# Value products that hold the values and stream two heads' probabilities, in a two-layer backbone with four token mixers

## The chip, the cores and the metric

One Trainium2 chip; the program runs on one of its cores. The metric is the device time of one execution in microseconds. The engines are TensorE (PE, with weight loads as PEld), VectorE (DVE), ScalarE (ACT), GpSimd (POOL) and SyncE (SP), each with its own queue of instructions; they meet at semaphores. PSUM has 8 banks of 512 fp32 columns, named here bank 0 to 7.

## The reference

Two layers (`DEPTH = 2`) over 128 context tokens and 512 latent tokens, width 1024. Each layer norms and modulates its input, projects it to all the mixers' inputs in one product, runs four token mixers of width 256 (retention; windowed attention with a sink; differential attention; multi-head latent attention, MLA), projects each mixer's output to 1024, merges the four with sigmoid gates, and ends with an output projection and a gated MLP. Context tokens see themselves, latent tokens see the latent tokens and the cached 128 context tokens. What matters here is the end of the three attentions, which all have 4 heads of 64 value columns:

```
window:        p = softmax(q k / 8 + mask, with sink logit);          o = p v
differential:  o = softmax(q1 k1) v - lam * softmax(q2 k2) v
               o = rmsnorm over each head's 64 columns * g_diff * (1 - lam_init)
MLA:           p = softmax(q k / sqrt(96));                           o = p v
each:          branch output = concat(heads of o) @ w_branch
```

The weights come as fp32. Large weight products are computed as three products of high and low parts (hi·hi, lo·hi, hi·lo); the attention's own products are one fp32 product each.

## The kernel before

Tokens are held in `T = 5` tiles of 128 (tile 0 is the context), so an attention has 20 heads in a row per branch and layer, numbered `a_` through all branches; in the differential one each has two maps. `br` is 1 for the window, 2 for the differential and 3 for the latent attention. A head of tile 0 has one key block of 128; a latent head has 3 or 4 in branch 1, and 5 in branches 2 and 3.

`attention(br)` exists once for each engine and runs `STEPS = 23` steps. In step i PE's queue has: the scores of head i (L792 in branch 1, where two heads are made every second step, L804 else), the transposes of the probabilities of head i-1 (L819, into bank 4 or 5), the first fill item, the value product of head i-2 (L831), the second fill item. The value product holds a block of transposed probabilities as weights (128x128) and streams the 64 value columns of a head, one instruction for each key block, into 64 columns of bank 6; the tokens are on the partitions of the result.

The fill items are other work, put in by a table that is written out (`fill_order`): a gate chunk (`gate_chunk`, 24 products of 320 columns, L684), a branch chunk (`branch_chunk`, L769, the product of a mixer's outputs of the branch before with `w_br`), a piece of the modulation (L695, 16 products) and its transposed row (L705). Items go strictly one after the other through bank 7: `fill` waits until the item before has been read out, a gate chunk or a modulation piece by ScalarE (L1245, L1192), a branch chunk or a modulation row by VectorE (L1589 in branches 2 and 3, L1586 in branch 1, L1534).

VectorE's queue in step i has: every fourth step the evacuation of a token tile from bank 6 (reciprocals of the denominators, L1643, and the product into `o_tm`, L1645); in branch 2 the combination of the two maps of head i-1 (L1653 to L1658); the softmax bias of head i (`softmax_bias`: a maximum over the scores, L1613, and a scaling, L1620, for each map); and then the reads of bank 7. ScalarE makes the exponentials (L1263) and copies the transposed probabilities to `probs_t` (L1271). There are four slots of probabilities and two of transposed ones.

`o_tm` has tokens on partitions. Before a mixer's output can go into L769, `o_transposes` (10 transposes, L751) and `take_o` on ScalarE bring it into `o_t` with channels on partitions. After branch 2, VectorE and ScalarE norm it by heads (L1818 to L1826, ScalarE L1410 and L1414), and it is transposed in the MLA stage (L1012). That stage (L978 to L1018) makes the latent attention's queries, keys and values in slots of a pair of banks each; slot k may be filled when slot k-4 has been copied out by ScalarE (L1402). VectorE rotates the queries there (`rope`, L1570 to L1576), ahead of the transposes L1018. The stage's second slot waits for the end of branch 2 on VectorE.

The layers are a hardware loop on each engine (`Fori`), with L840 (a transposition of the small vectors) and sums of squares (L712) at its head on PE. The semaphores count through the layers, and each count waited for is the loop's index times the signal's count per layer plus a constant.

## Time and profile before

| | us |
|---|---|
| median of 3 runs | 2593.49 (2593.43 to 2594.24) |
| the profiled execution | 2593.88 |
| its span | 2592.1 |
| mean granted clock of TensorE | 0.969 |
| PE busy | 2472.2 |
| DVE busy | 1162.7 |
| ACT busy | 883.4 |
| POOL busy | 753.2 |

The profile has layer 1 from 0 to 1303 us and layer 2 from 1303 on. In layer 2 the window attention runs from 1497 to 1580, the differential one from 1658 to 1799, the MLA stage to 1822 and the latent attention to 1957; the rest is products of weights. Times in rows are from the span's start. A matmul's row gives its duration with the pipeline's fill in it, so the distance between the starts of two is what one costs. "[1.18 <-ACT dk_t L1384]" means that the engine stood idle for 1.18 us until that instruction of ScalarE was done.

### The profile page before, as it was taken

The numbers are of one execution on the slowest core, as the hardware profiler recorded it, in microseconds if no ns is written. First come the engines' busy times: TensorE is split into PE (matmuls) and PEld (weight loads), VectorE is DVE, ScalarE is ACT, GpSimd is POOL, SyncE is SP. The second block draws the span as 40 slices with busy tenths as digits, with TensorE's granted clock in tenths as the row PEclk, the third lists the DMA queues.
The fourth block names the chain that finished last, engine by engine and source line by source line (L and its number), as shares of the span: only waits on it lengthen the run. The fifth ranks groups of instructions, "written<-read, shape, count | busy, mean of one in ns | idle before, by whom it ended". The sixth has DMA issues, their size and how long they took to land.

```text
span 2592.1 us, 41615 instructions
## 1 busy us (share of the span) xinstructions
PE 2472.2 (95%) x16003; PEld 2248.1 (87%) x16003; DVE 1162.7 (45%) x2006; ACT 883.4 (34%) x1488; POOL 753.2 (29%) x519
## 2 busy tenths in 40 slices
PE   5999999999998999999979999999999989999998
PEld 3887787878898999999958877877789989999998
DVE  3233336532235762663732333365223357627446
ACT  3424334443223441332243332445332143313221
POOL 1311131011132544444323202211012325535442
PEclk7989999999999999999979899999999989999999
DMA  7412222122322222221172122322223212222211
GB/s 267 137 37 68 87 76 74 52 82 82 103 85 66 66 82 77 71 82 58 47 264 73 46 78 71 96 66 64 78 82 102 82 54 67 81 75 73 82 61 54
DMA packets 234468, 216.85 MB, mean 84 GB/s; under 512 B 8590, under 2 KB 217878, under 8 KB 234006
## 3 DMA queue, kind: packets, MB, share of 16 engines
q1 hardware_dynamic: 226614, 193.99, 23.7%
q10 hardware_dynamic: 7648, 20.09, 2.3%
q8 instruction: 132, 2.16, 0.3%
q14 instruction: 74, 0.61, 0.1%
HBM read 204.98 MB, written 9.08 MB: 83 GB/s over the span
## 4 chain that ended last, share of the span: by engine, by line
issue 70%; POOL 29%; PE 1%; DVE 0%; POOLq 0%; DVEq 0%; ACT 0%
POOL w_lo L640 29%; PE ps L684 1%; POOLq L637 0%; DVE y_tm L1934 0%; PE ps L1158 0%; PE ps L1151 0%; DVEq L232 0%; DVE x L1856 0%; DVE ss L1850 0%; DVE sq L1848 0%; ACT st L1494 0%; POOLq L632 0%; POOL token L631 0%; POOLq L640 0%; DVEq L1904 0%
## 5 line engine op out<-in xcount | busy, mean ns | idle before, releaser
L640 POOL TENSOR_TENSOR w_lo<-raw,w_hi 128x512 fp32r<-128x512 f32 (+1 forms) x512 | 752.8, 1502 | 1805.1 <-ACT w_hi L1185 1805.1
L684 PE MATMUL ps<-h_hi,w_hi 128*128 128x320 f32 x2432 | 633.2, 316 | 20.4 <-DVE gprod L1589 8.2
L684 PE MATMUL ps<-h_lo,w_hi 128*128 128x320 f32 x2432 | 620.6, 311 | 0.0
L684 PE MATMUL ps<-h_hi,w_lo 128*128 128x320 f32 x2432 | 620.3, 311 | 0.0
L684 PEld LDWEIGHTS ps<-h_hi,w_hi 128*128 128x128 f32 x2432 | 427.1, 190 | 31.9 <-DVE h_lo L1560 8.4
L684 PEld LDWEIGHTS ps<-h_lo,w_hi 128*128 128x128 f32 x2432 | 426.6, 190 | 0.2
L684 PEld LDWEIGHTS ps<-h_hi,w_lo 128*128 128x128 f32 x2432 | 426.3, 189 | 0.0
L1185 ACT ACTIVATE w_hi<-raw 128x2048 fp32r<-128x2048 f32 (+2 forms) x132 | 245.7, 1861 | 339.9 <-PE ps L684 241.5
L1613 DVE TENSOR_REDUCE stat<-ps 128x1 f32<-128x640 f32 (+3 forms) x160 | 108.4, 677 | 281.7 <-PE ps L804 256.6
L740 PE MATMUL ps<-w_hi,h_hi 128*128 128x512 f32 (+1 forms) x480 | 182.7, 381 | 13.3 <-DVE h_lo L1560 12.2
L740 PE MATMUL ps<-w_lo,h_hi 128*128 128x512 f32 (+1 forms) x480 | 181.4, 378 | 0.0
L740 PE MATMUL ps<-w_hi,h_lo 128*128 128x512 f32 (+1 forms) x480 | 180.9, 377 | 0.0
L1856 DVE SCALAR_TENSOR_TENSOR x<-ps,mod,x 128x128 f32<-128x128 f32 (+4 forms) x192 | 72.2, 433 | 219.0 <-PE ps L684 218.7
L684 PE MATMUL ps<-a_hi,w_hi 128*128 128x322 f32 x704 | 162.6, 312 | 2.2 <-DVE a_lo L1900 1.4
L684 PE MATMUL ps<-a_lo,w_hi 128*128 128x322 f32 x704 | 161.6, 311 | 0.0
L684 PE MATMUL ps<-a_hi,w_lo 128*128 128x322 f32 x704 | 161.5, 311 | 0.0
L1885 DVE TENSOR_SCALAR conv<-u_pad,vcol 128x642 f32<-128x642 f32 x88 | 91.8, 1044 | 152.6 <-ACT u_pad L1476 151.0
L1263 ACT ACTIVATE probs<-ps,stat 128x640 f32<-128x640 f32 (+3 forms) x160 | 107.6, 673 | 101.6 <-DVE stat L1620 98.9
L769 PE MATMUL ps<-o_t,w_br 128*128 128x320 f32 x384 | 122.3, 441 | 4.3 <-ACT x L1245 2.1
L1476 ACT ACTIVATE u_pad<-ps,vcol 128x128 f32<-128x128 f32 (+2 forms) x264 | 91.9, 448 | 89.0 <-PE ps L684 89.0
L684 PEld LDWEIGHTS ps<-a_hi,w_hi 128*128 128x128 f32 x704 | 118.8, 190 | 3.3 <-DVE a_lo L1900 1.9
L1484 ACT ACTIVATE usig<-conv 128x642 f32<-128x642 f32 x44 | 32.7, 743 | 259.4 <-DVE conv L1889 259.4
(254 smaller groups left out, 3304.3 us busy)
## 6 DMA issues: line engine op xcount, KB each, us to landing
raw<-in_w_mod SPq DMA_DIRECT2D x48, 1024.0 KB, 6.2
raw<-in_w_up SPq DMA_DIRECT2D x88, 512.0 KB, 4.6
raw<-in_w_gate SPq DMA_DIRECT2D x32, 1024.0 KB, 5.5
raw<-in_w_in SPq DMA_DIRECT2D x20, 1024.0 KB, 5.2
raw<-in_w_down SPq DMA_DIRECT2D x16, 1024.0 KB, 5.0
w_br<-in_w_branch ACTq DMA_DIRECT2D x8, 1024.0 KB, 6.1
raw<-in_w_out SPq DMA_DIRECT2D x8, 1024.0 KB, 5.1
raw<-in_w_down SPq DMA_DIRECT2D x8, 768.0 KB, 4.7
```

The costliest lines, as they stand in the source:

```text
L640: ins = nc.gpsimd.tensor_tensor(w_lo[s % WS][:, c0:c1], raw[u % RAW][:, c0:c1], w_hi[s % WS][:, c0:c1].bitcast(F32), ALU.subtract)
L684: ins = mm(out, w_at(w_hl[wi]), at_(x_hl[xi]), start=first and q == 0, stop=final and q == 2)
L740: last = mm(bank(b, 0, n), (h_hi, h_lo)[xi][:, k, t * P:(t + 1) * P], w_hl[wi][:, k4, :], start=k == 0 and q == 0, stop=k == KD - 1 and q ...
L769: last = mm(bank(7, 0, HALF), w_br[:, k, m * P:(m + 1) * P], o_t[:, k, half * HALF:(half + 1) * HALF], start=k == 0, stop=k == 1)
L1185: act_(w_hi[s % WS][:, 0:n], raw[u % RAW][:, 0:n], ACT.Copy).then_inc(hi_done.sem, 1)
L1263: act_(probs[:, m % 4, 0:nk], bank(2 * (m % 2), 0, nk), ACT.Exp, bias=bias, scale=SCALES[br], accum_out=stat[:, 2, m % 8:m % 8 + 1]).then_ ...
L1476: ins = act_(u[:, d0:d0 + n], bank(s4 + 2 * part + b, c0, c0 + n), ACT.Identity, bias=bias)
L1484: act_(usig[:], conv[:, 1, :], ACT.Sigmoid).then_inc(sg_done.sem, 1)
L1613: V.tensor_reduce(stat[:, 0, col], bank(b, 0, nk), AX.X, ALU.max).then_inc(vstep.sem, 1)
L1856: ins = stt(x[:, k, c0:c0 + n], src, mod[:, gate0 + k, w:w + 1], x[:, k, c0:c0 + n], ALU.mult, ALU.add)
L1885: ts(cv, u[:, 0:PADDED], col(WCONV[0]), col(BCONV), ALU.mult, ALU.add).then_inc(vstep.sem, 1)
```

## The change

- **Value products.** The product now holds a head's values (128x64) as weights and streams 128 columns of transposed probabilities. Two heads go at a time, the even one into partitions 0 to 63 of bank 6 and the odd one into 64 to 127, on the two column halves of the array. This is done every second step (L852), for heads i-4 and i-3, one pair of instructions for each key block. `LAG = 2`: the transposes in step i are those of head i-2 (L839); `STEPS` is 24.
- **Outputs born transposed.** The result has channels on partitions. ScalarE copies a token tile of it straight into `o_t` (`take_heads`), of which there are two now; `o_transposes` and `take_o` stay for the retention only. In branch 2 ScalarE also writes the squares, `o_sq`.
- **Normed maps.** As the denominators can no longer be applied by row to the result, VectorE norms each head's probabilities (`probs_normed`) before they are transposed: reciprocal and a scaling of all columns; in branch 2 a scaling of the second map and a sum with the first. L1643, L1645 and the small L1654 and L1656 go. Branch 2 has six slots of probabilities, and there are four of transposed ones.
- **Norm by heads.** The sums of squares over 64 partitions are made by 8 products a layer with `ones` in the MLA stage, ScalarE takes the square root of 128x640 twice, and VectorE the reciprocal and a product, each of 128x640, twice (L1833, L1835), ahead of the rotation. `g_diff` becomes a column of `vcol`. The slots' order of banks is changed, and it is the fourth slot that waits for branch 2's end.
- **Waits.** PE waits for the branch chunks that are still to be read (`b_read`) ahead of the fourth in-product and of the second gate tile, since `o_t` or the bank would be overwritten.
- **Loops.** `Fori` over the layers is written out on all engines, so every count is a constant.

PE in the differential attention, tile 1 on, in a row before: transposes, branch chunk, value product, gate chunk (`z_88` holds the values, `o_t` the mixer's outputs of the branch before).

```order
L819 MATMUL ps<-const,probs 128x128 [waits probs_t_ready]
L819 MATMUL ps<-const,probs 128x128 x4
L778 REGISTER_ALU
L769 MATMUL ps<-o_t,w_br 128x320 [waits branch_loaded,gate_chunk_ready]
L769 MATMUL ps<-o_t,w_br 128x320
L831 MATMUL ps<-z_88,probs_t 128x64 [waits probs_t_ready]
L831 MATMUL ps<-z_88,probs_t 128x64 x3
L831 MATMUL ps<-cache,probs_t 128x64
L684 MATMUL ps<-h_hi,w_hi_56 128x320 [waits w_low_ready,branch_chunk_gated]
L684 MATMUL ps<-h_lo,w_hi_56 128x320
L684 MATMUL ps<-h_hi,w_lo_58 128x320
```

The same place with the change, an odd step:

```order
L839 MATMUL ps<-const,probs 128x128 [waits probs_t_ready,probs_normed]
L839 MATMUL ps<-const,probs 128x128 x4
L792 MATMUL ps<-o_t_125,w_br 128x320 [waits branch_loaded,gate_chunk_ready]
L792 MATMUL ps<-o_t_125,w_br 128x320
L707 MATMUL ps<-h_hi,w_hi_55 128x320 [waits w_low_ready,branch_chunk_gated]
L707 MATMUL ps<-h_lo,w_hi_55 128x320
```

And an even step, where a piece of the modulation comes second:

```order
L839 MATMUL ps<-const,probs_x 128x128 [waits probs_t_ready,probs_normed]
L839 MATMUL ps<-const,probs_x 128x128 x4
L792 MATMUL ps<-o_t_125,w_br 128x320 [waits branch_loaded,gate_chunk_ready]
L792 MATMUL ps<-o_t_125,w_br 128x320
L852 MATMUL ps<-probs_u_102,z_85 64x128 [waits probs_t_ready]
L852 MATMUL ps<-probs_u_102,z_85 64x128 x7
L852 MATMUL ps<-probs_u_102,cache 64x128 x2
L718 MATMUL ps<-raw_53,cond_c 32x256 [waits mod_row_ready,raw_loaded1,branch_chunk_gated]
L718 MATMUL ps<-raw_53,cond_c 32x256 x7
```

In the odd step nothing stands between the branch chunk and the gate chunk that waits for its reading; in the even one ten value products with 64 columns of weights stand there (five pairs of instructions, each two records in the trace), where five with 128 stood in every step.

VectorE between the two last attentions, before (`post` are squares that ScalarE made):

```order
L1818 COPY stat<-stat 128x1 [waits head_out]
L1820 TENSOR_REDUCE st_83<-post 128x20 [waits post_by_scalar]
L1822 RECIPROCAL st_83<-st_83 128x20 [waits post_by_scalar]
L1823 REGISTER_ALU
L1824 TENSOR_TENSOR o_tm<-o_tm,st_83 128x1280 [waits vector_step]
L1825 REGISTER_ALU
L1826 TENSOR_TENSOR o_tm<-o_tm,g_diff 128x1280 [waits vector_step]
L1828 ISA
L1570 TENSOR_TENSOR rope_95<-z_mq,const 128x4x8 [waits mla_ready]
```

With the change (`o_rms` are the square roots; two branch chunks' sums stand ahead):

```order
L1615 SCALAR_TENSOR_TENSOR gprod<-gs,ps 128x320 [waits branch_chunk_product,gate_chunk_ready]
L1619 TENSOR_TENSOR x<-x,gprod 128x320 [waits branch_chunk_gated]
L1833 RECIPROCAL o_rms<-o_rms 128x640 [waits mla_ready]
L1835 SCALAR_TENSOR_TENSOR o_t_124<-o_t_124,vcol,o_rms 128x640 [waits vector_step]
L1833 RECIPROCAL o_rms<-o_rms 128x640 [waits mla_ready]
L1835 SCALAR_TENSOR_TENSOR o_t_124<-o_t_124,vcol,o_rms 128x640 [waits vector_step]
L1596 TENSOR_TENSOR rope_92<-z_mq,const 128x4x8 [waits mla_ready]
```

A reduction, a reciprocal of 20 elements and two products of 1280 have become two reciprocals and two products of 640 each, and the rotation still stands behind them.

The core of the diff:

```diff
-        pv_mm, oev_done = Signal("pv_product", N_HEADS), Signal("head_out", 3 * T)
+        pv_mm, oev_done = Signal("pv_product", N_HEADS // 2), Signal("heads_out", 3 * T)
...
+        LAG = 2
+        STEPS = 4 * T + LAG + 2
...
-                        if 2 <= i <= 4 * T + 1:
-                            a_ = head0 + i - 2
+                        if LAG + 1 <= i <= 4 * T + LAG and (i - LAG) % 2 == 0:
+                            a_ = head0 + i - LAG - 2
...
                             for j, b in enumerate(kb):
-                                last = mm(bank(6, 64 * h, 64 * h + 64), probs_t[:, a_ % 2, j, :], values(br, b, h),
-                                          start=j == 0, stop=j == len(kb) - 1)
+                                for odd in range(2):
+                                    last = mm(ps[64 * odd:64 * odd + 64, 6 * BANK + 64 * h:6 * BANK + 64 * h + P], values(br, b, h + odd),
+                                              turned(a_ + odd)[:, j, :], start=j == 0, stop=j == len(kb) - 1)
                             last.then_inc(pv_mm.sem, 1)
...
+                for c2 in range(2):
+                    b = slot()
+                    for q in range(2):
+                        for odd in range(2):
+                            rows_ = slice(64 * odd, 64 * odd + 64)
+                            last = mm(ps[rows_, (b + q) * BANK:(b + q) * BANK + HALF], ones[rows_, 0:64], o_sq[rows_, c2, q * HALF:(q + 1) * HALF],
+                                      start=True, stop=True)
+                    last.then_inc(mla_mm.sem, 1)
...
+                def take_heads(br, t):
+
+                    sc.wait_ge(pv_mm.sem, now(pv_mm, 2 * (T * (br - 1) + t + 1)))
+                    src = bank(6, 0, BW).rearrange("p (k n) -> p k n", k=2)
+                    if br == 2:
+                        act_(o_sq[:, :, t * P:(t + 1) * P], src, ACT.Square)
+                    act_(o_t[br % 2][:, :, t * P:(t + 1) * P], src, ACT.Copy).then_inc(oev_done.sem, 1)
...
+                    def probs_normed(a_):
+
+                        nk = P * len(key_blocks(br, HEADS[a_][1]))
+                        m = FIRST_MAP[a_]
+                        maps = 2 if br == 2 else 1
+                        c0 = m % 8
+                        den, rec = stat[:, 2, c0:c0 + maps], stat[:, 4, c0:c0 + maps]
+                        ve.wait_ge(exp_done.sem, now(exp_done, m + maps))
+                        if br == 1:
+                            tt(stat[:, 5, c0:c0 + 1], den, stat[:, 3, c0:c0 + 1], ALU.add).then_inc(vstep.sem, 1)
+                            ve.wait_ge(vstep.sem, step())
+                            den = stat[:, 5, c0:c0 + 1]
+                        V.reciprocal(rec, den).then_inc(vstep.sem, 1)
+                        ve.wait_ge(vstep.sem, step())
+                        p = prob(m)[:, 0:nk]
+                        if br == 2:
+                            p2 = prob(m + 1)[:, 0:nk]
+                            ts(p2, p2, stat[:, 4, c0 + 1:c0 + 2], lam[:], ALU.mult, ALU.mult).then_inc(vstep.sem, 1)
+                            ve.wait_ge(vstep.sem, step())
+                            stt(p, p, stat[:, 4, c0:c0 + 1], p2, ALU.mult, ALU.add).then_inc(norm_done.sem, 1)
+                        else:
+                            ts(p, p, rec, None, ALU.mult).then_inc(norm_done.sem, 1)
+
...
+                        if 1 <= i <= 4 * T:
+                            probs_normed(head0 + i - 1)
...
+                for c2 in range(2):
+                    ve.wait_ge(mla_done.sem, now(mla_done, 4 + c2 + 1))
+                    V.reciprocal(o_rms[:, c2, :], o_rms[:, c2, :]).then_inc(vstep.sem, 1)
+                    ve.wait_ge(vstep.sem, step())
+                    stt(o_t[0][:, c2, :], o_t[0][:, c2, :], vcol[:, GDIFF:GDIFF + 1], o_rms[:, c2, :], ALU.mult, ALU.mult).then_inc(diff_o.sem, 1)
```

## Rows read from the trace of the kernel before

**Rows 1.** The page, part 1: busy us (share of the span) xinstructions

```profile
PE 2472.2 (95%) x16003; PEld 2248.1 (87%) x16003; DVE 1162.7 (45%) x2006; ACT 883.4 (34%) x1488; POOL 753.2 (29%) x519
```

**Rows 2.** Timeline, PE, a step with five key blocks: start, us, instruction

```profile
1774.01 1.35 PE L804 MATMUL ps<-dk_t,dq_t 32*128 32x512 f32 x8
...
1775.89 1.24 PE L769 MATMUL ps<-o_t,w_br 128*128 128x320 f32 x4
1776.97 1.00 PE L831 MATMUL ps<-z,probs_t 128*128 128x64 f32 x8
...
1778.01 0.39 PE L684 MATMUL ps<-h_hi,w_hi 128*128 128x320 f32 x1
```

**Rows 3.** Timeline, DVE, the same step

```profile
1777.20 0.15 DVE L1620 TENSOR_SCALAR stat<-stat 128x1 f32<-128x1 f32 x1
1777.38 0.49 DVE L1589 SCALAR_TENSOR_TENSOR gprod<-gs,ps 128x320 f32<-128x320 f32 x1
```

**Rows 4.** Busy us of L831 alone: stretch, its length, PE, PEld, clock, DMA, GB/s

```profile
0.00:2592.00 2592.00, 122.68 (x912) 122.49 (x912) 0.97 0.26 84
```

**Rows 5.** Timeline, PE, column-half products of the retention in layer 2

```profile
1406.70 0.69 PE L874 MATMUL ps<-z,kd 128*64 128x64 f32 x16 [0.19 <-DVE kd L1739]
1407.31 0.41 PE L684 MATMUL ps<-h_hi,w_hi 128*128 128x320 f32 x1
1407.56 0.31 PE L684 MATMUL ps<-h_lo,w_hi 128*128 128x320 f32 x1
```

**Rows 6.** Timeline, PE, two hand-overs of bank 7 in token tile 0

```profile
1663.12 1.34 PE L769 MATMUL ps<-o_t,w_br 128*128 128x320 f32 x4
1665.12 0.41 PE L684 MATMUL ps<-h_hi,w_hi 128*128 128x320 f32 x1 [0.66 <-DVE gprod L1589]
...
1673.31 0.58 PE L705 MATMUL ps<-const,mod_row 128*128 128x2 f32 x4
...
1674.29 0.42 PE L684 MATMUL ps<-h_hi,w_hi 128*128 128x320 f32 x1
```

**Rows 7.** Timeline, PE, between the two last attentions

```profile
1799.17 0.71 PE L978 MATMUL ps<-const,z 128*128 128x128 f32 x5
...
1818.26 2.35 PE L1018 MATMUL ps<-const,z_mq 128*96 128x128 f32 x20
1821.71 0.48 PE L804 MATMUL ps<-mk_t,mq_t 96*128 96x128 f32 x2 [1.10 <-ACT mq_t L1402]
```

**Rows 8.** Timelines of ACT and of DVE there

```profile
1803.01 2.72 ACT L1402 ACTIVATE mk_t<-ps 32x3072 f32<-32x3072 f32 x1
...
1812.68 0.49 DVE L1570 TENSOR_TENSOR rope<-z_mq,const 128x32 f32<-128x32 f32 x4
...
1816.70 0.29 DVE L1576 TENSOR_TENSOR z_mq<-z_mq,rope 128x128 f32<-128x128 f32 x1
```

**Rows 9.** DVE groups by form, us busy, mean ns of one, idle before

```profile
L1822 DVE RECIPROCAL st<-st 128x20 f32<-128x20 f32 x2 | 0.6, 278 | 1.8 <-ACT st L1414 1.8
L1699 DVE RECIPROCAL dec_t<-dec_t 128x12 f32<-128x12 f32 x2 | 0.5, 228 | 0.1
```

**Rows 10.** Timeline, PE, layer 1; then a stretch with granted clock (PEclk)

```profile
453.23 0.95 PE L819 MATMUL ps<-const,probs 128*128 128x128 f32 x5 [2.05 <-DVE probs L1658]
...
453.60:460.60 7.00, 7.00 (x32) 7.00 (x31) 2.71 (x9) 2.37 (x5) 0.00 (x0) 0.51 0.64 224
```

**Rows 11.** Timeline, PE, between the layers, and after the last product

```profile
1303.59 0.97 PE L840 MATMUL ps<-const,rows 96*128 96x96 f32 x4 [7.62 <-issue]
...
2577.52 2.30 PE L1151 MATMUL ps<-ones,ss 128*128 128x1 f32 x10 [3.02 <-DVE ss L1850]
```

**Rows 12.** Timeline, PE, the end of the window attention

```profile
1572.02 0.92 PE L792 MATMUL ps<-wk_t,wq_t 64*128 64x384 f32 x4
...
1575.60 0.55 PE L819 MATMUL ps<-const,probs 128*128 128x128 f32 x3 [1.24 <-ACT probs L1263]
...
1579.99 0.77 PE L740 MATMUL ps<-w_hi,h_hi 128*128 128x512 f32 x1
```

211 lines of the change are left out of this document (81 added, 130 removed).

## The prediction

> **What bounds the kernel now.** I read the busy totals first: PE is busy 2472 of 2592 us [rows 1], so the end is set by PE's own queue and by the few places where PE waits. The next view is PE's order of time in one large step of the differential attention [rows 2], with VectorE beside it [rows 3]; the reader should see that the product of probabilities and values (L831) sits in front of the gate chunk (L684), and that the gate chunk may not start before VectorE has read the branch chunk out of the same PSUM bank 7 (L1589). Then come the group of L831 itself [rows 4], the only column-half pairs the kernel already has [rows 5], a bank-7 hand-over with nothing in it [rows 6], the stage between the two last attentions [rows 7, 8], VectorE's durations [rows 9], a stretch at the low clock [rows 10], the layer boundary [rows 11] and the end of the window attention [rows 12]. The sum is made against the profiled execution, 2593.9 us (span 2592.1 and 1.8 outside it); the median is 0.4 below that.
>
> **What the change offers.** L831 has 912 records (an fp32 product is two) that hold PE for 122.7 us, overlaps counted once [rows 4]. Ten of them (eight shown, and two on the cache's values behind them) take from 1776.97 to 1778.01, 1.04 us, so one about 0.11 [rows 2]. In the new form two products on the column halves stream 128 columns. The kernel's own pairs stream 64: sixteen records from 1406.70 to 1407.31, 0.61 us, so 76 ns for each of the eight pairs with entry and exit in it [rows 5], and a pair costs about 0.06 in its middle. At twice the columns a pair should cost about 0.11, that is 0.055 a record. The nominal gain is 912 x 0.055 = 50 us. Against it stands the change of form: after the pairs the first gate product is followed 0.25 us later by the second (1407.31, 1407.56), where two such products usually stand 0.15 apart, and with the same loss on entry and on exit I put 0.25 us on each group of pairs (0.1 to 0.35).
>
> The Trainium skill, "TensorEngine Tiling (Array Packing)", section "Performance Considerations", recommends exactly this swap with column tiling for values of 64 columns, and its table gives up to 2x; by that alone the kernel would end near 2593.9 - 50 = 2544. Its section "Key Properties" says that a change of tiling mode drains the engine; by that rule, the trace agrees, with the 0.1 us of [rows 5].
>
> **Why little of the 50 us arrives.** *Differential attention, per layer.* A large step starts with scores at 1774.01. VectorE has finished both biases at 1777.20 + 0.15, 3.34 us after the start, and only then reads the branch chunk, 1777.38 + 0.49 = 1777.87 [rows 3]. PE starts the gate chunk at 1778.01 [rows 2]. L831 thus only filled a wait that VectorE sets: without it the gate chunk could start at about 1777.92, 0.09 us earlier. In odd steps the new kernel has no value product, and gains those 0.09 us (with a modulation row in the place of the branch chunk, which VectorE reads behind the same biases, it loses as much): 0. In even steps it has ten pairs, 10 x 0.11 + 0.25 = 1.35 us in the place of 1.04, and these are behind the wait's end: about +0.25 (0.31 less what the wait leaves) in each of 7 large steps, +1.75 (the two pairs of token tile 0 have one key block and hide). The transposes run two steps late, not one, so the stall at 453.23, where PE waited 2.05 us for L1658, goes, and with it perhaps what follows it: from 453.6 to 460.6 the granted clock is 0.51, the lower of its two levels (1.2 and 2.4 GHz), and 7.0 us at that level lose 3.4 [rows 10]. The new kernel doesn't lose the cause (GpSimd's copy slows VectorE there), so I take -1.6 of the 2.05 + 3.4 (bounds -5.4 and 0). The end of the branch gets longer by one more scaling of 640 columns on VectorE (1.0 by L1589's rate) and a copy of ScalarE of 0.7 that lay beside a product: +1.7. C = +1.75 - 1.6 + 1.7 = +1.9.
>
> *Window attention.* VectorE now norms each map (reciprocal, sum, scaling: 0.15 + 0.16 + 0.6 = 0.9 us; by L1589's 0.49 for 320 columns [rows 3] the scaling of 384 is 0.6, and the small ones are no longer than the 0.15 of L1620) before it takes the next bias and the branch chunk. In seven odd steps there is no value product to hide that, and I put 0.19 us on each, +1.3 (0 to 2.5). Its tail, from the last scores at 1572.02 to the in-product at 1579.99, is 7.97 us [rows 12]; the norm with 0.9, a copy of ScalarE that was beside a product 0.7, the change of form 0.25 and the rest at the low clock 0.25 make +2.1. A = +3.4.
>
> *Before the differential attention* ten transposes (L751) and two copies of ScalarE go: the copies stand in ScalarE's queue in front of those that the first scores wait for, -1.1 us. B = -1.1.
>
> *The stage between the attentions.* Before, it takes from 1799.17 to 1821.71, 22.5 us [rows 7]. Now VectorE inverts two maps of 128x640 and multiplies twice ahead of the rotary step. The largest reciprocal shown has 20 elements in a row: 278 ns, against 228 for 12 [rows 9], which is 6.25 ns an element. That gives about 4.1 us for 640; at the rate of L1589, 0.49 for 320 columns [rows 3], it would be 1.0. I take 4.1, as those rows are of the operation itself. With the square root at 8.3 us after the stage's start (behind the 2.72 us copy mk_t [rows 8]), 2 x (4.1 + 1.0) = 10.2 ends at 18.5, and the rotary step, 4.3 us (1812.68 to 1816.99 [rows 8]), at 22.8. PE's other work there (19.1 us from 1799.17 to 1818.26 [rows 7], 1.1 less for the transposes L1012 and 2.2 more for eight products of sums of squares in two records each) is done at 20.2; it waits 2.5, then needs 3.4 for L1018 and its copies (1818.26 to 1821.71 [rows 7]). The attention starts at 26.1, not 22.5: D = +3.6 (+0.4 with the short reciprocal, +6 with a longer one).
>
> The Trainium skill, "VectorE: DVE Perf Modes", section "First, the fixed hardware budget", says that a reciprocal runs as an iterative divide with a repeat count of 8; with the page's clock of 0.96 GHz an estimate is 5.3 us for 640 elements, with which D would be about +6. [rows 9] are on the side of a slow operation, but below that.
>
> A wait of 2 us here may be followed by the low clock, as those of 1.24 [rows 12] and 2.05 us [rows 10] were: 3.4 us at even odds, E = +1.7 (0 to 3.4).
>
> *Last attention.* There is one map a head, so VectorE is less loaded. In odd steps bank 7 is handed on in about 2.00 us without a value product (1663.12 to 1665.12 [rows 6]), against 1776.97 + 1.04 - 1775.89 = 2.12 with one [rows 2]: -0.12 in five. A modulation row is handed on in 0.98 (1673.31 to 1674.29 [rows 6]), where its own 0.4 and a head's 1.04 make 1.45: -0.47 in three, so -2.0 together. Seven even steps lose 0.25, +1.75, and the tail, a pair and its norm and copy, +0.95. The ten transposes behind it go, -1.1. F = -0.4.
>
> *Layer sum:* A 3.4 + B -1.1 + C 1.9 + D 3.6 + E 1.7 + F -0.4 = +9.1, twice +18.2.
>
> *The loops written out.* Between the layers PE stands idle for 7.62 us, for nothing that is shown (<-issue), then runs L840 (0.97) and only then the next layer's sums of squares: 8.6 us. At the program's end the same sums L1151 follow the last product after 3.02, where PE waits for VectorE [rows 11]. I take the 5.5 us between the two as the price of the loop's jump, and it goes: G = -5.5 (0 to -7.6). The register instructions inside the steps lie in PE's queue ahead of their matmuls and cost nothing I can see elsewhere.
>
> Sum: 2593.9 + 18.2 - 5.5 = 2606.6, less 0.4 for the median: 2606.
>
> **Rivals.** (1) *The hand-overs stay hidden and PE keeps the work it saves.* The 50 us less 32 groups x 2 x 0.25 = 15 for the changes of form, the 5.5 of the loops and 3 for the transposes, with +5 for the two stages: about 2555. Against it: [rows 2, 3] show the wait ending 0.09 us ahead of the gate chunk, and [rows 6], where no value product stands in between, 2.00 us from branch chunk to gate chunk (1663.12 to 1665.12), hardly less than the 2.12 with it. For it: the late transposes give VectorE a step of slack. 0.13. (2) *The wide reciprocal is short, or PE's other work covers it.* D = +0.4, E = 0: per layer -4.9, so 2606 - 10 = 2596, no difference that can be told. That rate is one of another operation, though. 0.2. (3) *The loop's jump isn't what the boundary waits for* (the loads of the next layer are): G = 0, 2612; 0.12. (4) *The halves don't run side by side at 128 columns:* a pair then costs 0.22, about 48 large groups x 1.1 us = +53: 2659. [rows 5] show pairs 0.06 apart, against it. 0.05. For my own case, with bank 7 as the bound and the stage longer, 0.5. The other side of my forecast is rival 1: its mechanism decides from the point at which VectorE's read of bank 7 comes more than 0.2 us before the value product's old end in most steps.
>
> **How the numbers follow.** The bounds of the terms together, without rivals 1 and 4, reach from about 2588 (D +0.4, E 0, A +1.5, C +0.5, G -7.6) to 2626 (D +6, E 3.4, A +5, C +3.3, G 0). Rivals 1 and 4 stay outside, 0.18; as rival 1 may come true in part (a third of its 39 us), the low end goes to 2580. A measurement of this kernel can tell about 0.2%, 2588.3 to 2598.7, from no change. Faster: rival 1 with 0.13 and 0.04 for the low end of rival 2; same: the rest of rival 2 and the low end of my own case, 0.2; slower: my case, rivals 3 and 4, 0.63.
>
> **What would show it.** In a large even step of the differential attention: pairs 0.11 apart, gate chunk 4.25 us after the scores. In an odd step: PE waiting about 0.8 us for the branch chunk's reading (L1615 of the new kernel) before the gate chunk, step length unchanged near 7.6. Between the attentions: two VectorE reciprocals of about 4 us and PE waiting about 2.5 us for the rotary step. At the boundary: PE starting the second layer some 3 us after its last product. If the gate chunk follows the branch chunk by much less than 2.0 us in odd steps, rival 1 holds; if the pairs are 0.22 apart, rival 4.

## The result, and the profile after

The changed kernel takes 2608.0 us (median of 5 runs, 2604.6 to 2608.8) against 2594.2 (5 runs, 2593.4 to 2595.8): the ratio is 1.005, 95% interval 1.0039 to 1.0061, so it is slower by about 13 us; all five lie above every execution of the kernel before that was taken, then and beside the experiments (2584.5 to 2601.0). The profiled execution took 2604.6 us, the lowest of the five, with a span of 2602.8 against 2592.1. The comparison of profiles below explains these 10.7 us.

First the page's busy line, and the busy time of the value products alone (L852 now; columns as in [rows 1] and [rows 4]):

```profile
PE 2449.3 (94%) x15975; PEld 2183.5 (84%) x15975; DVE 1226.6 (47%) x2094; ACT 887.9 (34%) x1516; POOL 756.3 (29%) x519
...
0.00:2602.00 2602.00, 64.74 (x912) 49.85 (x912) 0.97 0.26 83
```

The 912 records hold PE for 64.7 us, where they held it for 122.7 [rows 4]. From the start of one record to the start of the next, without the pipeline's tail, they hold it for 61.5 instead of 111.0 us in the same two traces: 49.5 us less, which is the 50 of the prediction. Yet PE's busy time fell by only 22.9 us (2472.2 to 2449.3), its idle time grew from 119.9 to 153.5 us, and the span grew. The table cuts the two profiles at the same places of PE's order: first window scores, first product of the in-product behind them, first scores of the differential branch, start of the stage between, first scores of the latent branch, sums of squares of the MLP. A number is the distance between two of these starts; the column of the loops is experiment 1 below.

| us, layer 1 / layer 2 | before | changed | loops alone |
|---|---|---|---|
| window branch | 87.7 / 87.5 | 92.8 / 95.0 | 86.4 / 85.3 |
| in-products, preparation | 77.9 / 78.2 | 77.4 / 77.9 | 78.3 / 76.4 |
| differential branch | 140.9 / 140.9 | 142.0 / 142.2 | 138.3 / 140.0 |
| stage between the attentions | 22.5 / 22.5 | 25.4 / 26.9 | 22.5 / 22.5 |
| latent branch, gates, output | 271.4 / 271.4 | 268.6 / 268.6 | 270.9 / 270.9 |
| first layer's MLP sums to second layer's window scores | 675.7 | 670.7 | 671.8 |
| start to first window scores | 216.3 | 217.0 | 218.0 |
| second layer's MLP sums to the end | 499.0 | 498.6 | 500.9 |
| window branch, without the clock's share | 85.7 / 85.9 | 88.7 / 89.8 | 85.1 / 85.3 |
| differential branch, the same | 137.5 / 137.5 | 138.6 / 138.8 | 136.6 / 136.6 |
| time at the lower clock, all | 159 | 171 | 150 |

The last line adds up (1 - granted clock) x 2 over windows of 2 us: how long TensorE stood at 1.2 GHz. Where PE has work, half of that is lost. The two lines above it take that half off, as the branch's length times (1 - granted clock); where PE waits, that takes off too much.

The length of a branch in one execution hangs on that time. The window branch has the same code in the changed kernel and in experiments 4, 7 and 8, and took 92.0 to 95.1 us in their eight layers; without the clock's share it is 88.7 to 90.1, 89.5 in the mean. A difference of 2 us between two profiles of this branch shows nothing by itself.

Two steps of the differential branch, an even and an odd one, in PE's timeline; they answer to [rows 2]. Of the gate chunk's 24 products the first is shown:

```profile
1772.17 1.35 PE L827 MATMUL ps<-dk_t,dq_t 32*128 32x512 f32 x8
...
1774.06 1.24 PE L792 MATMUL ps<-o_t,w_br 128*128 128x320 f32 x4
1775.23 1.09 PE L852 MATMUL ps<-probs_t,z 128*64 128x128 f32 x16
1776.15 0.39 PE L852 MATMUL ps<-probs_t,cache 128*64 128x128 f32 x4
1776.47 0.42 PE L707 MATMUL ps<-h_hi,w_hi 128*128 128x320 f32 x1
...
1780.18 1.36 PE L827 MATMUL ps<-dk_t,dq_t 32*128 32x512 f32 x8
...
1782.07 1.24 PE L792 MATMUL ps<-o_t,w_br 128*128 128x320 f32 x4
1783.97 0.42 PE L707 MATMUL ps<-h_hi,w_hi 128*128 128x320 f32 x1 [0.66 <-DVE gprod L1615]
...
1787.68 0.70 PE L827 MATMUL ps<-dk_t,dq_t 32*128 32x512 f32 x2
```

From scores to scores the even step takes 1780.18 - 1772.17 = 8.01 us and the odd one 1787.68 - 1780.18 = 7.50; before it was 7.70 in each, so a pair of steps is 0.11 us longer. The pairs take 1.24 us, 0.20 more than a head took before, for twice the heads. In the odd step PE stands 0.66 us before the gate chunk, and from branch chunk to gate chunk it is 1.90 us. What the pairs save is spent as a wait, one step later. Even steps with a piece of the modulation grow less, from 5.12 to 5.30.

The end of the window branch, on PE:

```profile
1577.15 1.48 PE L815 MATMUL ps<-wk_t,wq_t 64*128 64x384 f32 x4
...
1581.78 0.55 PE L839 MATMUL ps<-const,probs 128*128 128x128 f32 x3 [1.18 <-DVE probs L1669]
1584.65 0.69 PE L852 MATMUL ps<-probs_t,z 128*64 128x128 f32 x8 [2.32 <-ACT o_t L1258]
...
1588.66 0.80 PE L763 MATMUL ps<-w_hi,h_hi 128*128 128x512 f32 x1
```

From the last scores to the in-product it is 11.5 us (1577.15 to 1588.66), against 7.97 in [rows 12]. The value products of heads 16 and 17 stand 2.32 us for a copy of ScalarE. VectorE, then ScalarE, at that place:

```profile
1583.89 0.16 DVE L1657 TENSOR_TENSOR stat<-stat 128x1 f32<-128x1 f32 x1 [0.92 <-ACT probs L1291]
...
1583.20 0.56 ACT L1291 ACTIVATE probs<-ps,stat 128x384 f32<-128x384 f32 x1
...
1583.76 0.48 ACT L1303 ACTIVATE probs_t<-ps 128x384 f32<-128x384 f32 x1
1584.13 0.38 ACT L1258 ACTIVATE o_t<-ps 128x256 f32<-128x256 f32 x1
```

Each round is a chain: the exponential (L1291), VectorE's wait of 0.92 us for it, the norm, and only behind the norm the bias of the next head; then the next exponential, and behind that in ScalarE's queue the copy of the transposed probabilities (L1303) and of the finished heads (L1258) that PE waits for.

The stage between the two last attentions, PE above and VectorE below:

```profile
1825.89 2.86 PE L1031 MATMUL ps<-raw,ckv_t 128*128 128x256 f32 x12
1830.85 4.05 PE L1038 MATMUL ps<-const,z_mq 128*96 128x128 f32 x20 [2.10 <-DVE z_mq L1602]
1835.69 0.49 PE L827 MATMUL ps<-mk_t,mq_t 96*128 96x128 f32 x2 [0.79 <-ACT mq_t L1434]
...
1816.50 4.15 DVE L1833 RECIPROCAL o_rms<-o_rms 128x640 f32<-128x640 f32 x1 [8.76 <-ACT o_rms L1443]
...
1821.49 4.15 DVE L1833 RECIPROCAL o_rms<-o_rms 128x640 f32<-128x640 f32 x1
...
1830.50 0.29 DVE L1602 TENSOR_TENSOR z_mq<-z_mq,rope 128x128 f32<-128x128 f32 x1
```

The wide reciprocals take 4.15 us each. The rotation ends behind both, at 1830.79, and PE waits 2.10 us for it.

The boundary between the layers, PE:

```profile
1302.93 0.45 PE L707 MATMUL ps<-a_hi,w_lo 128*128 128x322 f32 x2
1304.68 0.65 PE L861 MATMUL ps<-const,rows 96*128 96x96 f32 x4 [1.30 <-DVE x L1865]
1306.40 1.28 PE L735 MATMUL ps<-ones,ss 128*128 128x1 f32 x10 [1.07 <-DVE ss L1859]
```

The 7.62 us of [rows 11] without a cause are gone; PE now waits for VectorE's last outputs and sums, and the sums of squares begin 3.5 us after the last product, as at the program's end.

### The profile page after: what moved, and what is told of

The parts are those of the page before. It is cut to its first block, busy times and chain, and to the rows that moved or that the text cites. A ratio compares the mean times of both kernels' runs of the same rounds, so it can differ in the third digit from the quotient of the medians.

```text
span 2602.8 us, 37943 instructions
## 1 busy us (share of the span) xinstructions
PE 2449.3 (94%) x15975; PEld 2183.5 (84%) x15975; DVE 1226.6 (47%) x2094; ACT 887.9 (34%) x1516; POOL 756.3 (29%) x519
## 4 chain that ended last, share of the span: by engine, by line
PE 85%; DVE 8%; ACT 3%; DMA 1%; issue 1%; POOL 1%; DVEq 0%; ACTq 0%; SPq 0%
PE ps L707 57%; PE ps L763 11%; PE ps L792 3%; PE ps L827 3%; DVE stat L1639 2%; PE ps L718 2%; PE ps L852 2%; PE ps L1063 1%; PE ps L839 1%; POOL w_lo L663 1%; PE ps L926 1%; DVE gprod L1615 1%; DVE o_rms L1833 1%; PE ps L923 1%; PE ps L815 1%
## 5 line engine op out<-in xcount | busy, mean ns | idle before, releaser
L663 POOL TENSOR_TENSOR w_lo<-raw,w_hi 128x512 fp32r<-128x512 f32 (+1 forms) x512 | 756.0, 1506 | 1812.0 <-ACT w_hi L1205 1812.0
L1898 DVE SCALAR_TENSOR_TENSOR conv<-u_pad,vcol,conv 128x642 f32<-128x642 f32 x88 | 118.6, 1348 | 3.1
```

The lines of the kernel that those rows point to most:

```text
L663: ins = nc.gpsimd.tensor_tensor(w_lo[s % WS][:, c0:c1], raw[u % RAW][:, c0:c1], w_hi[s % WS][:, c0:c1].bitcast(F32), ALU.subtract)
L1898: ins = stt(cv, u[:, 2:2 + PADDED], col(WCONV[2]), cv, ALU.mult, ALU.add)
```

## The experiments

All ratios are to the kernel before on the same chip; the changed kernel has 1.0050. Times of single medians vary by a few us from chip to chip, so the ratios and the phases of the profiles carry the argument.

**1. The loops alone.** On every engine:

```diff
-            with pe.Fori(0, DEPTH) as li:
+            for li in range(DEPTH):
```

> The kernel before with nothing changed but the loops over the layers, written out on every engine. Theory (the loop's jump costs time at the boundary between the layers): the next layer starts 5 us earlier, 2594 to 2589 us, and nothing else moves. Rival (the boundary waits for the next layer's loads, or the gain of the changed kernel there has another source): no change, 2594.

2579.6 us, ratio 0.9955 (0.9941 to 0.9969): about 12 us faster, more than twice what was expected. Its boundary on PE:

```profile
1294.14 0.45 PE L684 MATMUL ps<-a_hi,w_lo 128*128 128x322 f32 x2
1295.88 0.64 PE L840 MATMUL ps<-const,rows 96*128 96x96 f32 x4 [1.30 <-DVE x L1854]
1297.60 1.44 PE L712 MATMUL ps<-ones,ss 128*128 128x1 f32 x10 [1.07 <-DVE ss L1848]
```

From the sums of squares of the first layer's MLP to the first ones of the next layer it is 483.2 us, against 487.8 before and 483.4 in the changed kernel: 4.6 us are the boundary's. From the window scores to the MLP's sums the two layers together are 9.7 us shorter than before; the start, the end and the rest of the middle are 4.3 us longer. Of the 9.7, 5.1 are the lower clock, which this execution has less of there; the stretch at the end of the second layer's window branch ([rows 12] stand in it) is missing. The other 4.6, 2.3 in each layer, are not clock. They are gained at the same places in both layers, where PE waits for another engine. The first piece of the modulation in the second layer's differential branch, before and with the loops alone:

```profile
1671.70 1.07 PE L695 MATMUL ps<-raw,cond_c 128*32 128x256 f32 x16 [0.67 <-DVE gprod L1589]
...
1661.10 1.07 PE L695 MATMUL ps<-raw,cond_c 128*32 128x256 f32 x16 [0.49 <-DVE gprod L1587]
```

VectorE's reading takes 0.49 us in both and ends at 1671.46 and 1661.05; PE goes on 0.24 us after it before, and 0.05 us with the loops written out. In the trace of the kernel before, PE's queue has in that gap an arithmetic instruction on a register, which works out a count from the loop's index, and then a semaphore's wait for it. The edit takes such instructions away (the program has 41615 instructions before and 37919 here), and the other waits that shrink lose 0.07 to 0.28 us.

Over all executions the clock has a small share: the mean granted clock is 0.9713 in these nine and 0.9705 in the nineteen of the kernel before, worth 2 of the 12 us. It also means that the rest of the change costs not 13 but about 25 us.

**2. Are the value products hidden?** In the kernel before:

```diff
-                            kb = key_blocks(br, t)
+                            kb = key_blocks(br, t)[:1]
```

> The kernel before, with the value product over the first key block of each head alone; 672 of its 912 records are left out, some 75 us of PE's time by 0.11 us each. The output isn't the reference's. Theory (value products lie in the wait for bank 7, which VectorE ends): only what stands beyond that wait is gained, about 1 us a layer in the differential branch, 3.5 in the latent one, 4 in the window branch and its tail: 2594 to about 2577. Rival (PE's work is the bound in the steps): about 2519.

2573.9 us, ratio 0.9939 (0.9921 to 0.9958); the span falls by 22.6 us for 672 records left out. With 75 us of work gone PE gets 22 us back: the differential branch gains 3.6 and 2.2 us, the window branch 3.8 and 3.6, the latent one 5.2 and 5.2; the stage between is 2.8 and 1.1 longer, 1.7 of the first by the lower clock. A branch chunk is followed by the same hand-over wait:

```profile
1770.18 0.33 PE L831 MATMUL ps<-z,probs_t 128*128 128x64 f32 x2
1771.31 1.07 PE L695 MATMUL ps<-raw,cond_c 128*32 128x256 f32 x16 [0.80 <-DVE gprod L1589]
```

PE stands 0.80 us for VectorE where the head's products stood. Leaving most of the value products out is worth under a third of their time, so in these steps making them shorter can hardly be worth more.

**3. The halves in turn.** In the changed kernel:

```diff
-                            for j, b in enumerate(kb):
-                                for odd in range(2):
+                            for odd in range(2):
+                                for j, b in enumerate(kb):
```

> The changed kernel, with all the blocks of the even head first and then all of the odd head, so that neighbouring products are on the same column half. Theory (neighbours on the two halves run side by side and that is what keeps a pair at 0.11 us): a pair's work takes 0.22 us, so about 1 us more in each of 14 large even steps a layer and some in the window branch, 2608 to about 2640. Rival (the halves never overlapped, the speed comes from the smaller weights): no change, 2608.

2628.5 us, ratio 1.0142 (1.012 to 1.0165): 24 us more than the changed kernel, less than the 32 expected. A row of this kernel, an even step's first ten records:

```profile
1792.16 1.14 PE L852 MATMUL ps<-probs_t,z 128*64 128x128 f32 x10
```

They hold PE for 1.14 us, where sixteen took 1.09 above. On the same half one record follows another after 0.109 us, on alternate halves two do. Before the change ten records took 1.04 us [rows 2], with twice the weights and half the streamed columns. So the swap by itself saves nothing; the halves side by side save it all. Some records at the seam of the two heads still run side by side, which is why the differential branch costs 4.9 and 4.6 us more and not 7. The halves do overlap; the rival on this is out.

**4. The wide reciprocals.**

```diff
-                    V.reciprocal(o_rms[:, c2, :], o_rms[:, c2, :]).then_inc(vstep.sem, 1)
+                    V.reciprocal(o_rms[:, c2, 0:20], o_rms[:, c2, 0:20]).then_inc(vstep.sem, 1)
```

> The changed kernel, with the two wide reciprocals of each layer over 20 columns in the place of 640; the rest of the columns stays without one, and the output isn't the reference's. Theory (the 4.15 us reciprocals delay the rotation, for which PE waits): the stage between the attentions gets 2.8 us shorter in the first layer and 4.4 in the second, 2608 to 2601. Rival (the stage is bound by ScalarE's copies and the square root): under 2 us in all, 2606 or more.

2597.9 us, ratio 1.0030 (1.0019 to 1.0042). The stage takes 23.06 us in both layers, 2.3 and 3.8 less, half a microsecond under what was expected in each. In the second layer the stretch at the lower clock in the stage is gone too; that stretch comes and goes by itself: in experiments 3, 5, 8 and 10, which leave the stage as it is, the stage takes 25.4 us in both layers. So 2.3 us a layer are the reciprocals'.

**5. The norm behind the biases, window branch.** The two lines `if 1 <= i <= 4 * T: probs_normed(head0 + i - 1)` stand behind the reads of bank 7 for `br == 1`:

```diff
-                        if 1 <= i <= 4 * T:
+                        if br > 1 and 1 <= i <= 4 * T:
                             probs_normed(head0 + i - 1)
...
+                        if br == 1 and 1 <= i <= 4 * T:
+                            probs_normed(head0 + i - 1)
```

> The changed kernel, with VectorE's norm of head i-1 in the window branch put behind the bias of head i and the reads of bank 7, not ahead of them; the same instructions. Theory (in the window branch VectorE stands at the norm waiting for the exponentials, and the biases and the reads of bank 7 queue behind it): the window branch gets 3 to 5 us shorter in each layer, 2608 to about 2600. Rival (it is the amount of VectorE's work, or ScalarE's copies, that make it longer): under 1 us a layer.

2599.3 us, ratio 1.0015 (1.0005 to 1.0024), 9 us under the changed kernel. The window branch takes 90.4 and 92.5 us, 2.4 less in each layer. But most of that is clock: without its share it is 89.2 and 88.5, against a mean of 89.5 with the old order. The last scores and the in-product in its timeline:

```profile
1573.33 0.92 PE L815 MATMUL ps<-wk_t,wq_t 64*128 64x384 f32 x4
...
1584.04 0.80 PE L763 MATMUL ps<-w_hi,h_hi 128*128 128x512 f32 x1
```

10.7 us instead of 11.5, and the tail stays long. The order by itself is worth some 0.7 us a layer, within the rival's 1; whether it is the new order that keeps the clock up, and so gives the median its 9 us, no run here separates.

**6. ScalarE's copies first, window branch.** The copies of transposed probabilities and of finished heads stand ahead of `exponentials()` of the same step for `br == 1`:

```diff
+                        if br > 1:
+                            exponentials()
                         if LAG <= i < 4 * T + LAG:
...
+                        if br == 1:
+                            exponentials()
```

> The changed kernel, with ScalarE's copies of transposed probabilities and of finished heads in the window branch put ahead of the exponential of the same step. Theory (at the branch's end the value products wait 2.3 us for a copy that queues behind an exponential): about 2 us a layer less in the window branch, 2608 to 2604. Rival (the exponential only moves behind the copy, and the chain has the same length): no change.

2606.2 us, ratio 1.0044 (1.0027 to 1.0061): not to be told from the changed kernel. The window branch takes 95.1 and 93.8 us, one up, one down; without the clock's share 88.2 and 89.1, against 88.7 and 89.8. The gain of 2 us a layer that the theory forecast isn't there, and the rival's account fits but for 0.7 us at most.

**7. The rotation between the norms by heads.**

```diff
+                head_norm(0)
                 rope(z_mq[:, 1:T, :].rearrange("p t (h c) -> p t h c", h=4)[:, :, :, 64:96], 4, 8, c("c8"), c("s8"), rope_tmp[3][:],
                      lambda t: ve.wait_ge(mla_done.sem, now(mla_done, 6 + t + 1)))\
                     .then_inc(rope_done.sem, 1)
+                head_norm(1)
```

> The changed kernel, with VectorE's rotation of the queries between the two norms by heads (reciprocal, product, rotation, reciprocal, product), not behind both; the same instructions. Theory (only the rotation's place makes PE wait, and the second norm is needed only by the next attention's first branch chunk): the stage between the attentions falls from 25.4 and 26.9 us to about 23, as with the narrow reciprocals, 2608 to 2602. Rival (the latent attention's start then waits for the second norm instead): no change.

2598.9 us, ratio 1.0017 (1.0006 to 1.0027), and 23.06 us for the stage in both layers, the same as without the reciprocals. PE, then VectorE:

```profile
1824.88 2.35 PE L1038 MATMUL ps<-const,z_mq 128*96 128x128 f32 x20
1828.15 0.49 PE L827 MATMUL ps<-mk_t,mq_t 96*128 96x128 f32 x2 [0.93 <-ACT mq_t L1434]
...
1821.82 0.29 DVE L1602 TENSOR_TENSOR z_mq<-z_mq,rope 128x128 f32<-128x128 f32 x1
1822.02 4.14 DVE L1833 RECIPROCAL o_rms<-o_rms 128x640 f32<-128x640 f32 x1
1826.20 0.89 DVE L1835 SCALAR_TENSOR_TENSOR o_t<-o_t,vcol,o_rms 128x640 f32<-128x640 f32 x1
```

The transposes L1038 follow L1031 without a wait. The second norm ends at 1827.09, before the latent attention starts at 1828.15. The same instructions in another order take back all that the reciprocals had cost. 0.5 us over the old 22.5 remain; that they are the sums of squares' is likely, but no run takes them out.

**8. The read of bank 7 between the two biases.**

```diff
+                        early = items[:1] if br == 2 and 0 < i < 4 * T else []
                         if i < 4 * T:
                             for m2 in range(2 if br == 2 else 1):
                                 softmax_bias(head0 + i, m2)
+                                if m2 == 0:
+                                    for kind, q in early:
+                                        take(kind, q)
```

> The changed kernel, with VectorE's read of bank 7 in the differential branch put between the biases of the two maps of a head, not behind both; the same instructions. Theory (PE's odd steps wait for that read, 1.26 us after the branch chunk's start at best with the biases in front): the read comes some 0.3 to 0.8 us earlier in the odd steps and the differential branch gets 3 to 5 us shorter in each layer, 2608 to 2600. Rival (the odd steps are bound by the scores of the next head or the exponentials): no change, or longer since the second exponential comes later.

2607.8 us, ratio 1.0049 (1.0032 to 1.0066): no change. The differential branch is 1.9 and 1.3 us longer in this execution, but with 3.4 us more at the lower clock in each layer; without the clock's share it is 138.8 and 138.4, against 138.6 and 138.8. In the changed kernel the read starts as soon as the second bias is through (its VectorE):

```profile
1755.37 0.15 DVE L1646 TENSOR_SCALAR stat<-stat 128x1 f32<-128x1 f32 x1
1755.46 0.49 DVE L1615 SCALAR_TENSOR_TENSOR gprod<-gs,ps 128x320 f32<-128x320 f32 x1
```

In this experiment VectorE is free at 1760.66 and waits for the branch chunk itself:

```profile
1760.51 0.15 DVE L1646 TENSOR_SCALAR stat<-stat 128x1 f32<-128x1 f32 x1
1761.52 0.49 DVE L1615 SCALAR_TENSOR_TENSOR gprod<-gs,ps 128x320 f32<-128x320 f32 x1 [0.85 <-PE ps L792]
...
1762.06 0.41 PE L707 MATMUL ps<-h_hi,w_hi 128*128 128x320 f32 x1 [0.66 <-DVE gprod L1615]
```

The gate chunk starts 3.79 us after the scores in either kernel (1758.27 to 1762.06, and 1752.21 to 1756.00). From the branch chunk (1760.16) it is 1.90 us, of which the chunk's own records hold PE for 1.08 (1775.89 to 1776.97 in [rows 2]): the pipeline's end, 0.49 us of reading and the two crossings between the engines take 0.82 us behind it, with VectorE idle before the reading. In the steps with a modulation row the read comes 0.7 us earlier, but the second map's exponential is later, and the next scores wait for it by as much. For a branch chunk the biases were a bound only by coincidence: the bare hand-over is equally late. For a modulation row they were one, but lifting it only moves the wait to the scores.

**9. The pairs split over two steps.** In even steps the first half of the key blocks, in the odd ones after them the rest:

```diff
+                                kb = list(enumerate(key_blocks(br, t)))
+                                cut_ = (len(kb) + 1) // 2
+                                for j, b in (kb[:cut_] if even else kb[cut_:]):
+                                    for odd in range(2):
```

> The changed kernel, with the value products of two heads spread over two steps: the first half of the key blocks in the even step, the rest in the odd one after it; the same products. Theory (in odd steps PE stands 0.8 us for the hand-over of bank 7 with nothing to do, and in even steps the 1.24 us of pairs reach 0.4 us beyond that wait): half of the pairs fits into each wait, every large even step gets 0.4 us shorter and no odd step longer, so 2.8 us a layer in the differential and in the latent branch each, 2608 to about 2597. Rival (two more changes of form and later copies of the heads eat it, or the steps have another bound): no change, 2608.

2595.5 us, ratio 1.0005 (0.9991 to 1.0019): 12 us less than the changed kernel. An even and an odd step:

```profile
1774.23 0.88 PE L856 MATMUL ps<-probs_t,z 128*64 128x128 f32 x12
1775.04 0.41 PE L707 MATMUL ps<-h_hi,w_hi 128*128 128x320 f32 x1
...
1778.75 1.35 PE L827 MATMUL ps<-dk_t,dq_t 32*128 32x512 f32 x8
...
1781.81 0.44 PE L856 MATMUL ps<-probs_t,z 128*64 128x128 f32 x4
1782.08 0.39 PE L856 MATMUL ps<-probs_t,cache 128*64 128x128 f32 x4
1782.54 0.42 PE L707 MATMUL ps<-h_hi,w_hi 128*128 128x320 f32 x1
...
1786.25 0.70 PE L827 MATMUL ps<-dk_t,dq_t 32*128 32x512 f32 x2
```

The odd step is 7.50 us (1778.75 to 1786.25) with eight records of the pairs in it, as long as it was with none; the even one has twelve and is 0.4 shorter. The differential branch takes 138.1 and 138.3 us, the latent one 266.3 twice: 3.8 and 3.9, 2.3 and 2.3 less. This shows that the odd steps had room, and how much. (1.7 us a layer of the differential branch's gain are clock; by steps the gain is 0.4 in each of the six large even ones.) The profiled execution's span is only 6.9 us under the changed kernel's, as it spends more time at the lower clock in the first layer's window branch and stage, which are 2.7 and 1.5 longer.

**10. The window branch with transposes one step behind.** `LAG = 1` for branch 1.

```diff
-        LAG = 2
-        STEPS = 4 * T + LAG + 2
+        LAGS = {1: 1, 2: 2, 3: 2}
```

> The changed kernel, with the transposes of the window branch one step behind the scores as before the change, not two; the value products stay in pairs, and the other branches are as changed. Theory (a part of the window branch's 5 and 7 us is the additional step at its end): about 2 us a layer less, 2608 to 2604. Rival (with one step PE waits in the steps for VectorE's norm, which now stands between exponential and transposes): each of some ten steps with little fill work waits 0.5 us and more, the window branch gets longer by 3 us or more a layer, 2614.

2613.9 us, ratio 1.0072 (1.0049 to 1.0096). The window branch takes 95.4 and 99.6 us, 2.6 and 4.6 more, and without the clock's share 93.2 and 93.9, some 4 over the 89.5. Two of PE's waits in the second layer:

```profile
1571.28 0.66 PE L839 MATMUL ps<-const,probs 128*128 128x128 f32 x4 [1.99 <-DVE probs L1670]
...
1580.20 0.66 PE L839 MATMUL ps<-const,probs 128*128 128x128 f32 x4 [2.45 <-DVE probs L1670]
```

The theory falls and the rival holds: with one step PE waits for the norm in the steps. The second step of delay is what the norm needs.

**11. Experiments 5, 7 and 9 together.** The three diffs above.

> The changed kernel with three of the edits together: the norm behind the biases in the window branch, the rotation between the two norms by heads, the pairs split over two steps. Theory (three waits at different places of PE's queue): the gains add up, 5 + 6 + 12 us, 2608 to 2585, which is 8 us under the kernel before. Rival (they share a cause, such as the low clock behind a wait): no better than the best of them alone, about 2596.

2583.7 us, ratio 0.9964 (0.9951 to 0.9977): 22 us under the changed kernel. The best of the three alone had 1.0005, and the intervals don't meet, so the rival is out. The stage is 2.3 and 3.8 us shorter, the differential branch 4.0 and 3.9, the latent one 2.3 twice, as in the experiments alone; the window branch takes 89.5 and 92.2, without the clock's share 89.5 and 88.2. The medians of the three would add up to 29 and not 22, so they may share a part, such as the lower clock.

**12. The window branch in its old form**, with 7 and 9 in the rest.

```diff
+                        if br == 1 and 2 <= i <= 4 * T + 1:
...
+                                last = mm(bank(6, 64 * h, 64 * h + 64), turned(a_)[:, j, :], values(br, b, h),
+                                          start=j == 0, stop=j == len(kb) - 1)
```

> The changed kernel with the rotation between the norms and the pairs split, and with the window branch in its old form: a value product for each head in each step with the probabilities as weights, no norm of the maps, evacuation by VectorE, ten transposes and two copies behind it. Theory (in the window branch the new form can only lose, in the two others it gains once the waits are filled): the window branch falls to the 86 us of the kernel with loops alone, 2608 to about 2573, under the 2580 of the loops alone. Rival (the window branch is long for another reason, such as the order of ScalarE's work or the low clock): window branch over 90 us, 2585 or more.

2576.7 us, ratio 0.9943 (0.9921 to 0.9965); span 2574.0. The window branch takes 86.4 and 86.0 us. That is the fastest of the kernels that leave nothing out, although its interval overlaps that of the loops alone (0.9941 to 0.9969), so between those two only the spans, 2574.0 and 2582.1, speak for it, one execution each. The 6 to 9 us that the changed kernel loses in the window branch against this one belong to the new form there, with norm, pairs and delay together. 3.7 and 4.6 of them remain without the clock's share (85.1 and 85.2 here), and no run takes these apart.

## Why the prediction was right, and where it wasn't

The predicted 2606 us stands against 2608, and the reason it rests on holds: most of the 50 us never arrive, since the products fill a wait. Experiments 2 and 9 show that directly. But that the number fits is in part luck: by experiment 1 the loops gave 12 us and not 5.5, and the rest of the change cost 25 and not 18. These two errors of over 6 us cancel. The signs that it named came close: pairs 0.109 us apart, the gate chunk 4.30 us after the scores in an even step (1772.17 to 1776.47), PE waiting 0.66 us and not 0.8 in an odd one. By its own steps, against the profile before, per layer:

- **A, window branch,** +3.4: measured +5.1 and +7.4. Without the clock's share it is +3.0 and +3.9, so the work was sized well; what the sum had too low is the lower clock in the branch, 2.1 and 3.5 us more, where it allowed 0.25 in the tail. The tail was put at +2.1 and is 11.5 - 8.0 = +3.5, with the chain of exponential, norm and bias, round by round, that the sum had as one norm. The norm ahead of the bias was named as the cause in the steps; experiment 5 gives it some 0.7. (Against the loops alone the branch has grown by 3.7 and 4.5, clock apart.)
- **B, preparation,** -1.1: -0.5 and -0.3. Mis-sized. The two copies of ScalarE did go (1.28 us at 374.39 in the kernel before), but it now stands 1.39 us for VectorE at that place (381.33).
- **C, differential branch,** +1.9: +1.0 and +1.3. The sign of both steps was right, the sizes were not: an even step costs 0.31 and not 0.25 more than before, but the odd one gains 0.20 and not 0.09. The step that failed is its reason, that VectorE's biases set the wait behind the branch chunk: experiment 8 takes the second one out of the way and nothing moves. The end of the branch was put at +1.7 and is +1.9 and +1.8, clock apart. And the stall of [rows 10] was expected to go for 1.6 us. The step that it stands in fell from 12.34 to 11.68 and 10.41 us, 1.7 of the second by the clock. But the wait didn't go; it moved to the hand-over of the modulation row in the same step, 2.91 us:

```profile
456.23 0.51 PE L728 MATMUL ps<-const,mod_row 128*128 128x2 f32 x4
459.65 0.64 PE L707 MATMUL ps<-h_hi,w_hi 128*128 128x320 f32 x1 [2.91 <-DVE mod L1560]
```

Its cause is the one that the prediction names: while GpSimd's copy runs (L663, 451.55 to 457.00), VectorE's norm takes 1.36 + 1.77 us, and 0.61 + 0.88 a step earlier.

- **D, the stage between,** +3.6, with E: +2.8 and +4.4. The reciprocal, taken as 4.1 us from a slope over 12 and 20 elements, is 4.15; PE's wait, put at 2.5, is 2.10. The rule of the Trainium skill ("VectorE: DVE Perf Modes", an iterative divide with a repeat count of 8) agrees in kind: 4.15 us for 640 columns against 0.89 for the product L1835 of the same width. The estimate of 5.3 us from it was too high.
- **E, the low clock behind that wait,** +1.7 at even odds: absent in the first layer; in the second the clock falls from 1830 on and the stage is 1.5 longer. With the stage unchanged (this kernel and experiments 3, 5, 6, 8, 9 and 10) it came in 4 of 14 layers.
- **F, latent branch,** -0.4: -2.8 in both, 0.5 of it by the loops. Mis-sized: an odd step gains 0.22 us with a branch chunk (1.89 to the gate chunk, against 2.11) and 0.70 with a modulation row (0.79 against 1.49), not 0.12 and 0.47. The 0.98 us of [rows 6], taken as a hand-over of a modulation row with nothing in it, has a head's two records in it (L831 at 1673.75). An even step loses 0.30, or 0.18 with a piece of the modulation.
- **G, the loops,** -5.5: -5.1 between the first MLP's sums and the second layer's window scores, 4.4 of it at the boundary alone (4.6 in experiment 1). For the boundary the mechanism was right. The step that failed is the next one, that the register instructions inside the steps cost nothing: without them PE's waits are shorter by 2.3 us in each layer, clock apart. Of the 3 us that are left of the 12, some 2 are the clock's.

Rivals 1 (the work saved is kept), 3 (the loops' jump isn't what the boundary waits for) and 4 (the halves don't overlap) are out by experiments 2, 1 and 3. (Rival 1's own sum is off by one: 32 x 2 x 0.25 is 16, so about 2556.) Rival 2 is out too, as the reciprocal takes 4.15 us and PE waits for it; but experiment 7 shows that order alone can hide it. Not foreseen at all was how much the low clock contributes: 12 us more of it in the changed kernel than before, up to 6 of the 10.7 us between the profiles.

The other rule, of the swap with column tiling ("TensorEngine Tiling (Array Packing)" in the Trainium skill, "Performance Considerations"), is borne out for the products, with 122.7 to 64.7 us of busy time. By that alone the kernel would have ended near 2544.

## What to carry to other kernels

Before work on PE is made cheaper, look what it stands in front of: if the instruction behind it waits for another engine, the saving is only worth what lies beyond that wait, and bunching the work in every second step leaves the wait bare in one and overshoots it in the other. Spread it so that each wait has its share (12 us here, by one edit). And a new operation on an in-order engine costs by its place: put it behind what others wait for, as the second norm by heads in experiment 7, before trying to make it shorter. Last, before a difference between two profiles of a stretch is read as the edit's, take off what the granted clock makes of it.

## What the runs showed of the hardware

- VectorE's reciprocal costs 6.2 ns a column: 278 ns for 20, 4.15 us for 640, where L1835, a product of two tensors of 640 columns with a scale, takes 0.89 us.
- Two fp32 records on the two column halves start 5 to 7 ns apart and a pair takes 0.109 us at 128 columns; on one half each record takes that. Ordered by halves (experiment 3), the first head's last records, on the cache's values, start at 1793.08 and 1793.19, when records of the second head already run (from 1792.87), so that they pair up.
- Handing a PSUM bank from PE to VectorE and back took 0.82 us beyond the last product, of which 0.49 were the reading, with VectorE idle before it.
- The hardware loops on the five engines left PE 4.6 us longer between two layers than code without them. Inside the layers, the instructions that work out counts from the loop's index made waits of PE longer by 0.07 to 0.28 us each, 2.3 us a layer.
- While GpSimd copied, VectorE's operations within SBUF took about twice as long (L1665 1.36 us and not 0.61, L1667 1.77 and not 0.88, on 640 columns); the reading of bank 7 (L1615, 452.29) kept its 0.49.
